# The two products of the rotary embedding, 640 columns wide, issued on GpSimd instead of VectorE

### What does this kernel compute?

```python
def rot(xh, pos):
    ang = pos.astype(jnp.float32)[:, None] * inv_freq[None, :]
    cos = jnp.cos(ang)[None, :, None, :]
    sin = jnp.sin(ang)[None, :, None, :]
    x1 = xh[..., :quarter].astype(jnp.float32)
    x2 = xh[..., quarter:].astype(jnp.float32)
    return jnp.concatenate([x1 * cos - x2 * sin, x1 * sin + x2 * cos], axis=-1)
out = jnp.concatenate([rot(x[..., :half], rows), rot(x[..., half:], cols)], axis=-1)
...
q_a = _axial_rope(_rms_norm(q_a, qn_a[l]), row_pos, col_pos)
k_a = _axial_rope(_rms_norm(k_a, kn_a[l]), row_pos, col_pos)
```

### What was edited?

The function `rope` moves word for word from VectorE's program into GpSimd's, where it is called once in each step, behind `rope_gain(it + 1)` and ahead of the loads that GpSimd issues. VectorE keeps the sum (`rope_add`).

```diff
@@ pool_program
+            def rope(x):
+
+                pool.wait_ge(s_eC, c_count(x, 1))
+                pool.wait_ge(s_rg, x + 1)
+                pool.wait_ge(s_raw, x)
+                parts = ((0, 512, 0), (512, 640, 1)) if x >= 2 else ((512, 640, 1),)
+                for c0, c1, qk in parts:
+                    nh = (c1 - c0) // HD
+                    e.tensor_tensor(v26(T1[:, c0:c1]), v26(raw[:, c0:c1]), ropeg[:, x % 2, qk, 0:1, :].to_broadcast([128, nh, HD]), ALU.mult)
+                    swapped = raw[:, c0:c1].rearrange("p (a b d) -> p a b d", b=2, d=16)[:, :, ::-1, :].rearrange("p (h a) b d -> p h a b d", a=2)
+                    table = ropeg[:, x % 2, qk, 1, :].rearrange("p (a b d) -> p a b d", a=2, b=2).unsqueeze(1).to_broadcast([128, nh, 2, 2, 16])
+                    ts = e.tensor_tensor(T2[:, c0:c1].rearrange("p (h a b d) -> p h a b d", a=2, b=2, d=16), swapped, table, ALU.mult)
+                ts.then_inc(s_rope, 1)
@@ pool_program, the loop
                 if it + 1 < NX:
                     rope_gain(it + 1)
+                if it < NX:
+                    rope(it)
                 if it == 1:
                     load_bias(0)
@@ dve_program
-            def rope(x):
...
@@ dve_program, between(it)
                 if x + 2 < NX:
                     x_norm(x + 2)
                 yield
-                if x < NX:
-                    rope(x)
                 if it >= NX:
                     take_xn2T(NORM2[it][0])
                 yield
```

### Where does the old version spend its time?

How to read it: one execution, slowest core, us unless ns; L and a number is a source line. 1 busy time by engine, 2 the same in 40 slices (tenths; PEclk the granted TensorE clock), 3 DMA queues, 4 the chain that set the end, 5 groups by cost and what they waited for, 6 DMA issues and landing times.

```text
span 1892.3 us, 34416 instructions; the slowest of 8 cores (1879.5 to 1892.3 us)
## 1 busy us (share of the span) xinstructions
PE 1719.2 (91%) x12538; PEld 849.3 (45%) x12538; DVE 932.1 (49%) x1673; ACT 795.0 (42%) x1356; POOL 64.6 (3%) x81
## 2 busy tenths in 40 slices
PE   5796788888888888887699999999999999999999
PEld 2443444444444444444444444444444444444444
DVE  1266788868867777776533233232323333333222
ACT  2366778867768877877732010110101101011010
POOL 1000000000000000000110000000000000000000
PEclk8898999999999999998799999999999999999999
DMA  9854433323124321119883301203011030210201
GB/s 286 284 147 103 110 104 115 116 70 115 71 71 107 91 71 59 49 59 169 167 165 81 111 24 64 70 1 123 12 67 67 1 123 12 78 56 12 78 1 67
DMA packets 61476, 169.11 MB, mean 89 GB/s; under 512 B 5504, under 2 KB 22528, under 8 KB 60288
## 3 DMA queue, kind: packets, MB, share of 16 engines
q1 hardware_dynamic: 42752, 144.04, 22.0%
q0 software_dynamic: 18560, 22.87, 8.3%
HBM read 156.21 MB, written 33.55 MB: 100 GB/s over the span
## 4 chain that ended last, share of the span: by engine, by line
PE 63%; ACT 11%; issue 10%; DVE 10%; DMA 4%; SPq 1%; DVEq 0%; ACTq 0%; POOLq 0%
PE p_po L929 16%; PE p_pss L911 16%; PE p_pss L906 16%; ACT t_P L1133 5%; PE p_fb L742 5%; PE p_fb L707 4%; PE p_po L854 2%; DMA t_stage<-w_mod 2%; PE p_pss L663 1%; DVE t_P L1241 1%; PE p_pss L827 1%; ACT t_raw L992 1%; DVE t_T L1187 1%; ACT t_junk L1024 1%; DVE t_xnT L1172 1%
## 5 line engine op out<-in xcount | busy, mean ns | idle before, releaser
L1148 ACT ACTIVATE t_sg<-p_pss 128x512 f32<-128x512 f32 x176 | 105.1, 597 | 779.9 <-PE p_pss L906 764.5
L1133 ACT ACTIVATE t_P<-p_pss 128x1024 bf16<-128x1024 f32 x378 | 380.0, 1018 | 114.8 <-PE p_pss L833 56.5
L911 PE MATMUL p_pss<-t_xn2T,t_wu 128*128 128x512 bf16 x1408 | 334.2, 380 | 4.2 <-DVE t_actT L1492 4.2
L906 PE MATMUL p_pss<-t_xn2T,t_wg 128*128 128x512 bf16 x1408 | 332.6, 379 | 0.0
L1492 DVE TENSOR_TENSOR t_actT<-p_pss,t_sg 128x512 bf16<-128x512 f32 x176 | 121.7, 692 | 409.8 <-PE p_pss L911 403.3
L929 PE MATMUL p_po<-t_wd,t_actT 128*128 128x512 bf16 x1408 | 305.2, 379 | 0.0
L707 PE MATMUL p_fb<-t_w_in_bf,t_xnT 128*128 128x512 bf16 (+1 forms) x1168 | 267.4, 364 | 3.0 <-ACT t_raw L992 1.3
L911 PEld LDWEIGHTS p_pss<-t_xn2T,t_wu 128*128 128x128 bf16 x1408 | 138.0, 98 | 171.5 <-issue 6.3
L929 PEld LDWEIGHTS p_po<-t_wd,t_actT 128*128 128x128 bf16 x1408 | 137.7, 98 | 166.1
L906 PEld LDWEIGHTS p_pss<-t_xn2T,t_wg 128*128 128x128 bf16 x1408 | 136.5, 98 | 159.1
L1503 DVE TENSOR_TENSOR t_tmp<-p_po,t_g_bc 128x512 f32<-128x512 f32 x64 | 44.3, 692 | 212.5 <-PE p_po L929 212.5
(11 more groups left out here) (149 smaller groups left out, 1503.7 us busy)
## 6 DMA issues: line engine op xcount, KB each, us to landing
t_stage<-w_mod SPq DMA_DIRECT2D x24, 1024.0 KB, 9.3
t_xt<-x SPq DMA_DIRECT2D x32, 512.0 KB, 4.2
t_xres<-x SPq DMA_DIRECT2D x32, 512.0 KB, 3.5
xs_scratch<-t_xres SPq DMA_DIRECT2D x32, 512.0 KB, 2.6
t_xin<-xs_scratch SPq DMA_DIRECT2D x32, 512.0 KB, 4.4
t_xrs<-xs_scratch SPq DMA_DIRECT2D x32, 512.0 KB, 3.7
out<-t_xrs SPq DMA_DIRECT2D x32, 512.0 KB, 2.6
t_wf<-w_in SPq DMA_DIRECT2D x8, 1152.0 KB, 20.8
```

The source lines that it names most:

```text
L906: mm = e.matmul(pg[J % 2], wg[g][:, k, jj * 128:(jj + 1) * 128], xn2T[blk % 2][:, k, :], start=(k == 0), stop=(k == 7))
L911: mm = e.matmul(pu[J % 2], wu[g][:, k, jj * 128:(jj + 1) * 128], xn2T[blk % 2][:, k, :], start=(k == 0), stop=(k == 7))
L1133: e.activation(P[:, G % RP, :], pss[G % 2][:], AF.Exp).then_inc(s_P, 1)
L1148: e.activation(sg[:], pg[J % 2], AF.Silu).then_inc(s_sg, 1)
```

### How long did it take before?

| what | value |
|---|---|
| time, median of 3 runs | 1893.67 us (1893.59 to 1895.09) |
| the profiled execution's own time | 1893.82 us |
| its span, slowest core (core 4) | 1892.3 us |
| spans of the 8 cores | 1879.5 to 1892.3 us |
| busy over the span: PE / DVE / ACT / POOL | 1719.2 (91%) / 932.1 (49%) / 795.0 (42%) / 64.6 (3%) us |
| busy from 500 to 860 us: PE / DVE / ACT / POOL | 315.32 / 259.90 / 282.75 / 17.48 us |
| busy from 960 to 1890 us: PE / DVE / ACT / POOL | 923.47 / 287.21 / 108.62 / 2.19 us |

### What was expected?

Waits between TensorE, ScalarE and VectorE were taken to pace each step, no engine being full. About 15 us of gain, less 1 or 2 us for memory, short steps 1 or 2 us either way, gave 1880 us, range 1862 to 1902.

### Faster or slower?

The kernel needs nearly the same time, 0.18% less.

Over 20 runs each, the changed kernel took 1891.42 us (median) and the kernel before 1896.01 us. The ratio is 0.9982, with a 95% interval of 0.9974 to 0.999. So the change makes the kernel faster by 0.18%, 3.4 us, a quarter of the 14 us that were forecast.

The account below looks back on a forecast made before the run.

Parts of the forecast that it names:

- VectorE's in-order stretch: Middle of an attention step: said to be on the chain of waits, with the rotation's products in it.
- The gain of a step: 28 steps with rotation and attention: about 0.8 us where VectorE fills the middle, perhaps 0.3 between, about 15 us together.
- The short steps ahead: Short steps ahead of the 28 with both rotation and attention: may add or cost 1 or 2 us.
- GpSimd's room: GpSimd from the keys' copy's end to VectorE's products' start: 6.7 us for products estimated at 4.75 us; later loads lose nothing.
- The way to the slower side: GpSimd needs about 8.5 us a tile, the sum waits nearly 2 us each step, ending near 1915 us; slower 0.19.
- The 1 or 2 us for the two engines in each other's way in memory: VectorE and GpSimd getting in each other's way in memory: 1 or 2 us taken off the gain.

### Why was the prediction wrong?

**The main cause.** The 1.94 us of products that left VectorE in each steady step stood between two waits and lay in slack. With the products on VectorE, on GpSimd or nowhere, an ordinary step in which nothing was stretched took 25.23 us (long) or 23.61 us (short). Behind them stands a mask that in a long step already started only 0.10 us after the end of the exponential it needs, and behind that mask the keys' copy, for which TensorE waits. What the move of the products gained came from the first six steps, 38.0 + 53.2 us before and 36.9 + 51.0 us after, where VectorE has folds and fills to do. Of these 3.3 us a kernel with GpSimd's products in steps 0 to 7 alone got the whole, and one with them in steps 8 to 33 alone 0.2 us. The timed gain, 3.4 us with an interval of 1.9 to 4.9 us, is not apportioned further: the two partial kernels ran 2.3 and 1.5 us below the kernel before, each with an interval that includes no change.

**The number.** 1891 us lies in the stated range of 1862 to 1902 us, but that is luck and no support: the range reached past the time before, 1894 us, and the gain in it was a quarter of the forecast and came from other steps.

**What was said to bound the kernel.** It was said that waits passing between the engines pace a step, and that VectorE's in-order stretch is on that chain. The chain did pass through the products, but that alone says only that nothing ended later there, not that the next wait is far off. One step of the kernel before, core 4, VectorE from the mask to the keys' copy, with the exponential (ACT) that the last mask needs:

```profile
293.13 0.69 DVE L1237 TENSOR_TENSOR t_P<-t_P,t_maskA 128x1024 bf16<-128x1024 bf16 x1 [2.78 <-ACT t_P L1133]
...
294.80 0.69 DVE L1184 TENSOR_TENSOR t_T<-t_raw,t_ropeg 128x512 f32<-128x512 f32 x1
...
298.69 1.02 ACT L1133 ACTIVATE t_P<-p_pss 128x1024 bf16<-128x1024 f32 x1
299.15 1.36 DVE L1241 TENSOR_TENSOR t_P<-t_P,t_ebias 128x1024 bf16<-128x1024 bf16 x2
300.43 0.22 DVE L1227 COPY t_kTa<-p_fb 128x128 bf16<-128x128 bf16 x1
```

The same step of the changed kernel, core 1:

```profile
291.61 0.69 DVE L1239 TENSOR_TENSOR t_P<-t_P,t_maskA 128x1024 bf16<-128x1024 bf16 x1 [2.77 <-ACT t_P L1149]
...
293.56 0.69 DVE L1286 COPY t_mT<-p_fb 128x1024 bf16<-128x1024 bf16 x1 [0.20 <-PE p_fb L750]
...
296.71 0.69 DVE L1243 TENSOR_TENSOR t_P<-t_P,t_ebias 128x1024 bf16<-128x1024 bf16 x1 [0.35 <-ACT t_P L1149]
297.17 1.02 ACT L1149 ACTIVATE t_P<-p_pss 128x1024 bf16<-128x1024 f32 x1
298.29 0.69 DVE L1243 TENSOR_TENSOR t_P<-t_P,t_ebias 128x1024 bf16<-128x1024 bf16 x1 [0.89 <-ACT t_P L1149]
298.90 0.22 DVE L1229 COPY t_kTa<-p_fb 128x128 bf16<-128x128 bf16 x1
```

Counted from the start of the first line, the copy of the keys starts at 300.43 - 293.13 = 7.30 us before and at 298.90 - 291.61 = 7.29 us after. In between VectorE now stands idle 0.20, 0.35 and 0.89 us, first for TensorE, then twice for an exponential. The exponential starts 5.56 us from that line in both (298.69 - 293.13 and 297.17 - 291.61).

**The gain of a step, 0.8 us long and 0.3 us short, 15 us in all.** This is the step that failed: it measured 0.00 us in both. The forecast took the room from the first of two masks alone, which could have started 0.8 us sooner. It did: 6.02 us from the first line above before, 5.10 us after. The second follows at once and needs the next exponential, and that row stood in the trace of before (core 4, timeline):

```profile
709.29 1.02 ACT L1133 ACTIVATE t_P<-p_pss 128x1024 bf16<-128x1024 f32 x1
...
709.73 1.38 DVE L1241 TENSOR_TENSOR t_P<-t_P,t_ebias 128x1024 bf16<-128x1024 bf16 x2
```

The exponential ends at 710.31, and the second of the two masks starts at about 710.42, so what follows it could move by 0.1 us at most. In the changed kernel a mask that had waited started 0.10 us behind the end of its exponential (298.29 and 298.19 above), so the real room was about 0.01 us. The keys' copy, for which TensorE waits, follows it. With the keys' copy moved ahead of the masks in the changed kernel the long step fell to 24.70 us and the short one to 23.08 us.

**The short steps ahead, said to add or cost 1 or 2 us.** They were mis-sized: steps 1 to 6 gave 3.3 us, all that the products' move gained, and 2.2 of it, in steps 4 to 6, came in every pair of kernels. More was there: with no products on any engine steps 4 to 6 alone gave 5.4 us and not 2.2. GpSimd's slower products stand on the chain in these steps. The chain of waits by line from 117 to 172 us, core 1, changed kernel:

```profile
by line: issue 18.7%; PE p_fb L723 12.0%; POOL t_T L606 7.7%; DVE t_qk_bf L1210 6.7%; DVE t_ms L1202 6.7%; DVE t_w_out_bf L1336 6.5%; POOL t_T L609 6.0%; ACT t_P L1149 5.9%; PE p_pss L679 4.7%; DVE t_xnT L1188 4.6%; PE p_pss L843 2.7%; PE p
```

13.7% of 55 us, 7.5 us, are GpSimd's products. In the same stretch before, VectorE's were 6.1%, 3.4 us.

**Not foreseen: the clock in steps 7 and 8.** Of the 3.3 us, 1.4 were given back there. The windows of these two steps on core 3, before and then after (behind the length, the busy us of TensorE's matmuls and weight loads, VectorE, ScalarE and GpSimd; the three last columns are granted clock, DMA share and GB/s):

```profile
169.14:200.76 31.62, 25.12 (x245) 12.80 (x243) 19.25 (x36) 23.46 (x38) 5.87 (x9) 0.91 0.41 72
200.76:227.44 26.68, 21.04 (x238) 11.11 (x237) 18.88 (x32) 23.31 (x38) 0.72 (x1) 1.00 0.40 118
```

```profile
171.06:204.98 33.92, 27.38 (x245) 13.76 (x243) 17.84 (x32) 23.64 (x38) 9.27 (x13) 0.83 0.51 109
204.98:232.59 27.61, 22.47 (x238) 11.71 (x237) 17.36 (x27) 23.39 (x38) 4.12 (x5) 0.94 0.43 118
```

Step 8 takes 26.7 us where the granted clock was 1.00 and 27.6 us where it was 0.94; before, six of eight cores had 1.00, after the change one of eight. In step 7 a clock of 0.90 or 0.91 goes with 31.6 to 32.2 us and one of 0.82 or 0.83 with 33.4 to 34.2 us (one core with 0.86 took 32.1). The DMA share does not sort these steps: 34.16 us went with 0.41. In the kernel with GpSimd's products in steps 0 to 7 alone steps 7 and 8 were 61.1 us too, with those in steps 8 to 33 alone 59.9 us. With a square of ScalarE shortened from step 8 on, nothing was given back: 59.3 us without the change and 59.2 us with it, step 8 at a clock of 1.00 in both. That the clock took the time is read from these rows; no run held the clock fixed to show it.

**GpSimd's room.** GpSimd was said to have 6.7 us for 4.75 us of products. This held in the steady steps: it took 3.63 us, and the sum never waited there. The way to the slower side (8.5 us a tile) did not come. The room was missing in step 1. The products of tile 1 stand behind `rope_gain` of tile 2 in GpSimd's order, and that waits for its table's DMA. Core 3, changed kernel (timeline):

```profile
89.42 0.73 POOL L596 TENSOR_TENSOR t_ropeg<-t_ropet,t_gA 128x256 f32<-128x256 f32 x1 [11.07 <-DMA t_ropet<-rope]
...
91.15 0.29 DVE L1196 TENSOR_TENSOR t_raw<-t_T,t_T 128x128 f32<-128x128 f32 x1 [2.15 <-POOL t_T L609]
```

The longest such wait of the sum was 0.4 to 3.7 us on the eight cores, and 1.2 to 6.5 us in the kernel with the shorter square; there steps 1 to 3 took 40.2 us with the change and 37.8 us without it. A kernel with the products ahead of the next `rope_gain` was not run.

**The 1 or 2 us for the two engines in each other's way in memory.** No run measures this alone. In the steady steps it cost nothing, since they did not change. In steps 4 to 6 the rows at the end of this text show both engines stretched, within the 3.2 us that GpSimd's products cost there.

### What carries over to other kernels?

Before an instruction that stands on the chain of waits is priced, follow its engine on to the next wait that would bind without it, and then to the next behind that: the smallest of these leads is what can be gained. Stretches with different work (here the filling of the pipeline and its steady steps) are to be priced apart, since the same instructions can be worth most of their length in one (5.4 us over three steps, of 1.94 us each) and nothing in the other. When work moves to another in-order engine, look at what stands ahead of it there and what that waits for. Mark steps by an instruction that the change doesn't move within its step.

### What did the runs show of the hardware?

In these traces GpSimd and VectorE stretch each other where long instructions of both meet. Beside VectorE's folds GpSimd's narrow products took three times as long as in a steady step (core 1, changed kernel, GpSimd's timeline):

```profile
155.28 1.27 POOL L606 TENSOR_TENSOR t_T<-t_raw,t_ropeg 128x512 f32<-128x512 f32 x1 [9.63 <-ACT t_vaug L1003]
156.50 1.83 POOL L609 TENSOR_TENSOR t_T<-t_raw,t_ropeg 128x512 f32<-128x512 f32 x1
158.29 1.44 POOL L606 TENSOR_TENSOR t_T<-t_raw,t_ropeg 128x128 f32<-128x128 f32 x1
159.70 1.43 POOL L609 TENSOR_TENSOR t_T<-t_raw,t_ropeg 128x128 f32<-128x128 f32 x1
```

and the pair of folds beside them, before and then after:

```profile
157.07 2.47 DVE L1334 SCALAR_TENSOR_TENSOR t_w_out_bf<-t_stage,t_cols,t_g_bc 128x1024 bf16<-128x1024 f32 x2
```

```profile
157.71 3.10 DVE L1336 SCALAR_TENSOR_TENSOR t_w_out_bf<-t_stage,t_cols,t_g_bc 128x1024 bf16<-128x1024 f32 x2
```

In a steady step the narrow product takes 0.46 us. The Trainium skill, SBUF — State Buffer, section "SBUF: two separate sides", states that the two engines share one pair of ports as an exclusive lock, which an instruction of VectorE with two inputs in SBUF contends for against a GpSimd instruction that reads SBUF, and that the one that comes second blocks. The trace agrees in that both engines' instructions lengthen, 1.44 us for 0.46 us and 3.10 us for 2.47 us; these rows do not tell blocking from sharing. The same pair of engines met in the kernel before: a mask took 1.13 us for 0.69 us beside `rope_gain`, and as the mask stands on the chain, its step took 25.67 us for 25.23 us. That was so in 29 of the 37 stretched steps of that kernel.
